# Output projection of the prompt attention: two row tiles together, by seven block products

### Which function is being tuned?

```python
def _gated_out(o, gate, w_out):
    return (o * jax.nn.silu(gate)) @ w_out
...
y_p = y_p + _gated_out(_att_prompt(q, k, v, iq, iw, ik), gate, att_w_out[l])
```

### What does the change do?

Two row tiles (a11, a12: the halves of the first tile's turned rows; a21, a22: of the second) are multiplied by the four 512x512 blocks of `wo` with seven block products of four matmuls each, where eight were used. Weight sums T1, T2, T4 and b22 - b12 are made once on GpSimd, T1 ahead of the first gating. Row sums S1, S2, a11 - a21 and S4 are made per pair on GpSimd (of the last pair on VectorE). VectorE and GpSimd add the products into the residual rows. The pairs are projected at tiles 2, 4 and 6, h = 5, and after the loop. Of the steps of the score search 36 stay in the loop and two stand in the last pair. The row tiles are stored in pairs, the last two behind the barrier. The new buffers lie in the space of `xnT`.

```diff
-NX_P, NX_B = 55, 93
+NX_P, NX_L, NX_B = 55, 91, 93
...
+    ORDER = ("11", "S2", "S1", "12", "S3", "S4", "22")
+    LAST_ORDER = ("11", "12", "S2", "S1", "S3", "S4", "22")
...
-            if (h == Y_AT and 1 <= i) or s == NH:
-                uses.append(("y", i - 1 if s < NH else NB - 1))
+            if (h == Y_AT and i in (2, 4, 6)) or s == NH:
+                uses.append(("y", i // 2 - 1))
...
+            def sums(p):                                  # GpSimd
+                pool.wait_ge(tp_evac, turned(("og", 2 * p + 1)))
+                if p >= 1:
+                    pool.wait_ge(prod, 7 * p)
+                link(pool.tensor_tensor(S1, a21, a22, ALU.add))
+                pool.tensor_tensor(S2, S1, a11, ALU.subtract)
+                pool.tensor_tensor(a21, a11, a21, ALU.subtract).then_inc(s_ok, 1)
+
+            def rows_out(p):
...
+                pool.wait_ge(u1_ok, p + 1)
+                pool.tensor_tensor(part(a, 1), part(a, 1), uv, ALU.add).then_inc(px12, 1)
+                if p < PAIRS - 1:
+                    pool.wait_ge(s_ok, p + 1)
+                    pool.wait_ge(prod, made(p, "S2"))
+                    pool.tensor_tensor(S2, a12, S2, ALU.subtract).then_inc(s4_ok, 1)
+                pool.wait_ge(u2_ok, p + 1)
+                pool.wait_ge(c22_ok, p + 1)
+                pool.tensor_tensor(part(b, 1), part(b, 1), uv, ALU.add)
+                pool.tensor_tensor(part(b, 0), part(b, 0), uv, ALU.add).then_inc(pxu2, 1)
...
-            for k in range(LAST_HALF):
+            pool.wait_ge(once, 32)
+            link(pool.tensor_tensor(T1, b12, b11, ALU.subtract))
+            gated(0)
+            gated(1)
+            pool.tensor_tensor(T2, b22, T1, ALU.subtract).then_inc(t_ok, 1)
+            gated(2)
+            gated(3)
+            sums(0)
+            pool.tensor_tensor(b12, b22, b12, ALU.subtract).then_inc(t_ok, 1)
+            pool.wait_ge(t_ok, 2)
+            pool.tensor_tensor(T4, T2, b21, ALU.subtract).then_inc(t_ok, 1)
+            for k in range(4, LAST_HALF):
                 gated(k)
+                if k % 4 == 0:
+                    rows_out(k // 4 - 1)
+                if k % 4 == 3:
+                    sums(k // 4)
...
-            def out_proj(i):
...
+            def product(p, name):                         # TensorE
+                last = p == PAIRS - 1
...
+                elif name == "S3":
+                    pe.wait_ge(u1_ok, p + 1)
+                    pe.wait_ge(t_ok, 2)
+                    dst, left, right, first, end = bank(p, 1), a21, b12, True, True
+                elif name == "S4":
+                    pe.wait_ge(c22_ok, p + 1)
+                    pe.wait_ge(s4_last if last else s4_ok, 1 if last else p + 1)
+                    dst, left, right, first, end = bank(p, 2), S2, b22, False, True
+                else:
+                    pe.wait_ge(c11_ok, p + 1)
+                    pe.wait_ge(t_ok, 3)
+                    dst, left, right, first, end = bank(p, 0), a22, T4, True, True
+                for k in range(4):
+                    ins = pe.matmul(dst, left[:, k, :], right[:, k, :], start=(first and k == 0), stop=(end and k == 3), skip_group_check=True)
+                ins.then_inc(prod, 1)
...
-                return (0.5 * i + 0.28 if i >= 3 and hc < NH - 3 else 0.0) + (13.9 if i >= 1 and h == Y_AT else 0.0)
+                return (0.5 * i + 0.28 if i >= 3 and hc < NH - 3 else 0.0) + (18.0 if i in (2, 4, 6) and h == Y_AT else 0.0)
...
+                if i in (2, 4, 6) and h == Y_AT:          # VectorE
+                    p = i // 2 - 1
+                    a, b, c = (min(first + k, end) for k in (1, 2, 3))
+                    between(dve, first, a)
+                    part1(p)
+                    between(dve, a, b)
+                    out22(p)
+                    out11(p)
+                    between(dve, b, c)
+                    part2(p)
+                    out12(p)
+                    out21(p)
+                    first = c
+                between(dve, first, end)
```

More of the change, by code:

```diff
@@ L1203, in prompt_attend @@
     LR = 3
-    OG_AT, Y_AT, RES_AT = 3, 4, 5
+    OG_AT, Y_AT = 3, 6
+    PAIRS = NB // 2
+    ORDER = ("11", "S2", "S1", "12", "S3", "S4", "22")
+    LAST_ORDER = ("11", "12", "S2", "S1", "S3", "S4", "22")
     SQUARE_AT, NORM_AT = 3, 6
@@ L1218, in prompt_attend @@
         pT = sb("pT_blk", [P, 2, NB, P])
-        ogT = sb("ogT_blk", [P, H, P])
+        room = keep["xnT"][:].rearrange("p k n -> p (k n)")
+        ogT = [sb("ogT_blk", [P, H, P])[:], room[:, 7680:8704].rearrange("p (h q) -> p h q", h=H)]
+        T1, T2, T4 = (room[:, 2048 * k:2048 * (k + 1)].rearrange("p (h n) -> p h n", h=4) for k in range(3))
+        S1, S2 = (room[:, 6144 + 512 * k:6144 + 512 * (k + 1)].rearrange("p (h q) -> p h q", h=4) for k in range(2))
+        uv = room[:, 7168:7680]
+        half1, half2 = slice(0, 4), slice(4, 8)
+        b11, b12, b21, b22 = (wo[:, hh, 512 * c:512 * (c + 1)] for hh in (half1, half2) for c in range(2))
+        a11, a12, a21, a22 = (ogT[t][:, hh, :] for t in range(2) for hh in (half1, half2))
         ring = ctx.enter_context(nc.psum_tensor("ring", [P, 2, SEQ], F32))
@@ L1235, in prompt_attend @@
         y_ok = sem("y_ok")
+        prod, t_ok, s_ok, s4_ok, s_last, s4_last, p1_ok, u1_ok, u2_ok, c11_ok, c12_ok, c22_ok, px12, pxu2 = (
+            sem("yp_" + t) for t in ("prod", "t_ok", "s_ok", "s4_ok", "s_last", "s4_last", "p1_ok", "u1_ok", "u2_ok", "c11_ok", "c12_ok", "c22_ok", "px12", "pxu2"))
         exp_ok = sem("p_ok")
@@ L1267, in tiles, with made, bank, blocks_before @@
             return hc // H + 1
+        def made(p, name):
+            return 7 * p + (ORDER if p < PAIRS - 1 else LAST_ORDER).index(name) + 1
+        def bank(p, k):
+            return ring[:, at["y", p] % 2, 512 * k:512 * (k + 1)] if k < 2 else ops[:, 0, :]
+        def blocks_before(hc):
+            return sum(H * i + Y_AT <= hc for i in (2, 4, 6))
+        def part(t, c):
+            return x[:, t % 2, 512 * c:512 * (c + 1)]
         def turned(t):
@@ L1294, in _ @@
                 if i + 2 < NB:
-                    sp.wait_ge(ring_done, at["l", i * H + H - 1] + 1)
+                    sp.wait_ge(ring_done, i * H + H)
                     load_q(i + 2)
@@ L1298, in _ @@
                     load_gate(i + 2)
[L1299 to L1310, removed]
+                if i % 2 == 1 and i < NB - 1:
+                    sp.wait_ge(y_ok, i // 2 + 1)
+                    for t in (i - 1, i):
+                        sp.dma_start(d["y1_d"][rows(t), :], x[:, t % 2, :]).then_inc(y_out[t % 2], 16)
+                    if i == 1:
+                        sp.wait_ge(heads_out[0], 16 * (4 * (NT // 2 + 1) + 1))
+                    for t in (i - 1, i):
+                        sp.wait_ge(y_out[t % 2], 16 * (t // 2 + 1))
+                        load_x(t + 2)
+                        if t < 2:
+                            sp.dma_start(nxt[:, t, :], d["y1_d"][rows(t), :]).then_inc(x1_in[t], 16)
                 if i == NORM_AT - 2:
@@ L1314, in _ @@
                     sp.dma_start(keep["w_z0"][:], d["dn_w_in"].rearrange("l (k p) n -> p (l k) n", p=P)[:, :, CONV:CONV + 512]).then_inc(env["stores"]["wz_in0"], 16)
+            env["last_rows"] = x
         @block.gpsimd
@@ L1319, in _ @@
             link(pool.memset(mhalf[:], -0.5))
+            def sums(p):
[6 more added lines that the diff above has]
+            def rows_out(p):
+                a, b = 2 * p, 2 * p + 1
+                for t in (a, b):
+                    pool.wait_ge(xb_in[t % 2], 16 * (p + 1))
+                pool.wait_ge(u1_ok, p + 1)
[8 more added lines that the diff above has]
+                pool.tensor_tensor(part(b, 0), part(b, 0), uv, ALU.add).then_inc(pxu2, 1)
             def gated(k):
@@ L1342, in _ @@
                     rms(1)
+            rows_out(PAIRS - 1)
         @block.tensor
@@ L1380, in weigh @@
                     pe.wait_ge(o_taken, hc - 1)
+                if hc % 2 == 0 and blocks_before(hc):
+                    pe.wait_ge(c12_ok, blocks_before(hc))
                 for k in range(tiles(hc)):
@@ L1390, in turn_out @@
                 turn(("og", i), og[:, i % 2, :], H)
-            def out_proj(i):
[L1393 to L1400, removed]
+            def product(p, name):
+                last = p == PAIRS - 1
+                if name == "11":
+                    claim(("y", p))
+                    pe.wait_ge(tp_evac, turned(("og", 2 * p if last else 2 * p + 1)))
+                    dst, left, right, first, end = bank(p, 0), a11, b11, True, False
+                elif name == "S2":
+                    pe.wait_ge(s_last if last else s_ok, 1 if last else p + 1)
+                    pe.wait_ge(t_ok, 1)
+                    dst, left, right, first, end = bank(p, 1), S2, T2, True, True
+                elif name == "S1":
+                    pe.wait_ge(o_taken, NH if last else H * (2 * p + 2) + Y_AT - 1)
```

(96 more changed lines are left out.)

### What did one profiled run look like?

The page is one execution under the profiler, slowest core; times in us unless marked ns, Lnnn a source line. Parts: engine busy times, 40 slices in busy tenths (PEclk is TensorE's granted clock), DMA queues, the critical chain, the costliest instruction groups (busy, mean ns, idle before and its releaser), DMA issues. The chain is left out here.

```text
span 1822.7 us, 26873 instructions
## 1 busy us (share of the span) xinstructions
PE 1698.6 (93%) x10109; PEld 969.8 (53%) x10109; DVE 1263.3 (69%) x2081; ACT 763.5 (42%) x1812; POOL 528.4 (29%) x632
## 2 busy tenths in 40 slices
PE   8988999999999999999999949999997879999999
PEld 6534434444446666664444424444444667767775
DVE  2399869999987799974775434535644778777673
ACT  2367877873134434332212312223212555645551
POOL 2502200000102111001246766767531512222320
PEclk9999999999999999999999979999998869999999
DMA  7406340100134212103215435455469543444321
GB/s 225 133 1 233 138 142 15 58 29 29 58 133 168 84 56 104 35 12 131 82 58 138 150 113 158 140 155 159 136 231 380 169 149 90 106 125 104 97 57 58
DMA packets 164024, 211.35 MB, mean 116 GB/s; under 512 B 45576, under 2 KB 114720, under 8 KB 163872
## 3 DMA queue, kind: packets, MB, share of 16 engines
q1 hardware_dynamic: 121912, 153.62, 25.9%
q0 software_dynamic: 16896, 50.35, 9.0%
q10 hardware_dynamic: 25088, 5.66, 1.5%
HBM read 165.86 MB, written 43.74 MB: 115 GB/s over the span
## 5 line engine op out<-in xcount | busy, mean ns | idle before, releaser
L2211 POOL DMA_INDIRECT home<-in_cache_v,rowidx x128 | 131.4, 1027 | 67.0 <-issue 36.0
L1578 POOL DMA_INDIRECT scores<-in_cache_k,rowidx x128 | 133.1, 1040 | 57.6 <-issue 34.6
L1189 DVE MAX8 top_v<-scores 128x8 f32<-128x4100 f32 x32 | 141.6, 4426 | 0.4
L1191 DVE FIND_INDEX8 top_i<-top_v,scores 128x8 uint32<-128x4100 f32 x32 | 141.5, 4423 | 0.0
L1193 DVE MATCH_REPLACE8 scores<-top_v,scores 128x4100 f32<-128x4100 f32 x32 | 141.2, 4413 | 0.0
L186 ACT ACTIVATE junk_topk_h<-key_mask,bs_cand 128x640 f32<-128x640 f32 (+1 forms) x104 | 102.0, 983 | 31.8 <-DVE bs_cand L196 25.8
L965 PE MATMUL acc<-w_out_att,xnT 128*128 128x512 f32 x256 | 112.7, 593 | 0.0
L1399 PE MATMUL ring<-w_out_att,ogT_blk 128*128 128x512 f32 x256 | 111.4, 593 | 1.0 <-ACT ogT_blk L1432 0.9
L965 PE MATMUL acc<-w_kvq,xnT 128*128 128x512 f32 x256 | 111.4, 593 | 0.0
L3600 PE MATMUL PY<-home,ogT_dn 128*128 128x512 f32 x224 | 101.7, 595 | 0.0
L2339 PE MATMUL acc_ch<-w_out_s,weight_sums 128*128 128x512 f32 x176 | 81.2, 603 | 14.3 <-DVE u_ch L2557 12.6
(11 more groups left out here) (560 smaller groups left out, 3583.0 us busy)
## 6 DMA issues: line engine op xcount, KB each, us to landing
S_s<-in_dn_w_in SPq DMA_DIRECT2D x24, 512.0 KB
qkv_d<-y_ch SPq DMA_DIRECT2D x24, 512.0 KB
qkv_t<-qkv_d SPq DMA_DIRECT2D x8, 1536.0 KB, 7.9
home<-in_dn_w_in SPq DMA_DIRECT2D x5, 2048.0 KB, 14.1
x<-in_x_all SPq DMA_DIRECT2D x8, 512.0 KB
w_kvq<-in_att_w_in SPq DMA_DIRECT2D x2, 2048.0 KB
qT_d<-qTb SPq DMA_DIRECT2D x8, 512.0 KB, 2.7
gate_d<-sgate SPq DMA_DIRECT2D x8, 512.0 KB, 3.1
```

The lines of the kernel that those rows point to most:

```text
L1189: link(dve.max(v, scores[:]))
L1191: dve.max_index(top_i[:, 8 * r:8 * r + 8], v, scores[:])
L1578: pool.indirect_dma_start(rows[:, j % KR, c, :], None, ck, bass.IndirectOffsetOnAxis(ap=idx[:, c, query(j):query(j) + 1], axis=0)).then_in ...
L2211: pool.indirect_dma_start(vg[:, j % VR, c, :], None, cv, bass.IndirectOffsetOnAxis(ap=rowidx[:, c, query(j):query(j) + 1], axis=0)).then_i ...
```

### How long did it take before?

| | us |
|---|---|
| median of 3 executions (lowest to highest) | 1823.47 (1816.7 to 1824.03) |
| profiled execution, own time | 1824.53 |
| its span in the trace | 1822.7 |
| TensorE busy in the span | 1698.6 (93%) |
| VectorE busy | 1263.3 (69%) |
| ScalarE busy | 763.5 (42%) |
| GpSimd busy | 528.4 (29%) |

### Faster or slower?

Change in run time: +1.3%.

The kernel after the change took 1846.88 us (median of 9 executions, 1837.86 to 1861.37), the kernel before 1823.23 us (median of 10). The ratio is 1.0134, with a 95% interval of 1.0100 to 1.0168. The profiled execution of after took 1838.75 us.

What follows compares the result with a forecast made beforehand. TensorE was taken to bound the prompt attention, with VectorE close behind. 13.9 us saved, less 9 us at the start, less 5 us for VectorE, came to about nothing: 1822 us, range 1811 to 1833.

Steps and rivals of the forecast that it cites:

- The saving: Output projection: seven block products for eight cut TensorE's time from 111.4 to 97.5 us, saving 13.9 us.
- The stand at the start: Stage start: GpSimd waits for output weights and sums them before its first gating, so TensorE stands about 9 us.
- The prediction's slower ending: Start's stand drops TensorE's clock and VectorE's lumps stall each pair 4 us more: near 1836 us, chance of slower 0.20.
- VectorE's share: From tile 3 on, VectorE becomes the later engine by some 4 us, counted as 5 us since scans come in lumps.
- A second step: Barrier behind the attention stage: it hands on the 13.9 us saved on the path that sets the stage's end.

Runs made afterwards that it cites:

- both edits: Changed kernel with the first two gatings ahead of the weight sum and without twelve replace passes in the loop: 1825.78 us, ratio 0.9990 to the kernel before.

### Why was the prediction wrong?

The forecast was no change, 1822 us: 13.9 us saved on TensorE, less 9 us for a stand at the start, less 5 us because VectorE becomes the later engine, and nothing behind the barrier that ends the stage. Measured were 1846.88 us, 24 us more than before. In the traces the stage itself grew by 10.7 us: VectorE cost 15.6 us, the start 9.0 us, the projections gave back 13.5 us and the end of the stage 0.5 us. The other 13 us of the medians' difference are not in the stage.

**The saving was right.** TensorE's time in the projection fell from 111.4 to 97.1 us, and inside the pairs the products follow each other without waits: each pair in the loop took 24.2 us, seven products of 3.5 us.

**The stand at the start was right.** GpSimd waits for the output weights and sums them before it gates the first tile. TensorE stood for 9.8 us, and the first three tiles grew by 9.0 us. With this late gating alone put into the kernel before they grew by 9.0 us too.
The GPSIMD Engine Reference of the Trainium skill, section 3.1 (Elementwise), gives 4497 ns on GpSimd and 2293 ns on VectorE for a two-input addition of 2048 float32 a partition. The trace agrees: 4496 ns for this sum, and 2291 ns for one of that shape on VectorE in the next stage.

The prediction's slower ending wanted two things: that the stand drops TensorE's clock, and that VectorE stalls each pair for 4 us more. The clock did drop: from 551.3 to 561.6 us, during the stand, it was at the lower of its two levels (1.2 GHz). But that is cheap here. Over the stage TensorE was busy at that level for 9.9 us instead of 6.6 us; in the kernel before with the late gating, 1.8 us at that level made a projection 0.9 us longer, so an estimated 1.7 us, part of the sums above.

**The step that failed is VectorE's share: put at 5 us, it cost 15.6 us and is the main cause of the longer stage.** The prediction counted VectorE's idle time as one sum, 3.1 us in 40 or about 15 us in all, let the longer work fill it, and added 1 us because the passes of the score search come in lumps of 4.4 us. The idle time was not filled. Busy time from the first logits of tile 3 to the last projection (PE, PEld, DVE, ACT, POOL; DVE is VectorE), before, after, and after without twelve of the passes:

```profile
sum 216.50, PE 211.07 PEld 142.63 DVE 195.58 ACT 88.04 POOL 26.30; mean PE 42.21 PEld 28.53 DVE 39.12 ACT 17.61 POOL 5.26
```
```profile
sum 235.20, PE 218.35 PEld 144.94 DVE 213.41 ACT 87.48 POOL 58.59; mean PE 43.67 PEld 28.99 DVE 42.68 ACT 17.50 POOL 11.72
```
```profile
sum 218.30, PE 213.38 PEld 143.37 DVE 161.34 ACT 88.09 POOL 58.49; mean PE 42.68 PEld 28.67 DVE 32.27 ACT 17.62 POOL 11.70
```

VectorE's work grew by 17.8 us and the stretch by 18.7 us (15.6 us of it outside the projections), so VectorE was idle for 20.9 us before and for 21.8 us after. One part of the growth is that the count was over the whole loop, 36 passes instead of 38. But the passes are spread in proportion to the room that the code sees, and the room moved. Before, each of tiles 1 and 2 had a projection and took passes (five in all). Now the first pair's projection, though it belongs to tile 2, is issued behind the first logits of tile 3. Counted from there, VectorE runs 36 passes instead of 33, in tiles 3 to 7, one after the other, 7, 4, 8, 6 and 11 instead of 5, 6, 7, 7 and 8, beside three pairs and not two.

The other part is where the passes stand. Before, each of these tiles had a projection, and VectorE was busy in all five for 69.0 of 69.7 us. Now only tiles 3, 5 and 7 have one, at their start; there VectorE waits for the pair's products and is idle for 11.7 of 72.7 us, and between the pairs it is full until the last heads of tile 7, which leave it idle for 8 us. Tiles 4 and 6 of the kernel after, which have no projection (PE, PEld, DVE, ACT, POOL; clock, DMA share, GB/s):

```profile
622.60:646.80 24.20, 22.84 (x155) 18.24 (x155) 24.13 (x26) 15.45 (x43) 8.19 (x7) 1.00 0.14 44
```
```profile
701.10:735.10 34.00, 31.94 (x202) 24.24 (x201) 33.86 (x28) 19.52 (x47) 9.20 (x8) 1.00 0.08 27
```

Without their projections tiles 3 to 7 grew by 1.9, 1.4, 3.3, 2.4 and 6.7 us. How it looks late in tile 7, behind the last pair of the loop (timeline of after: start, duration, engine, and in brackets the idle time before; `lm<-ring` is the masking of a head, `nmx_blk` its maximum, MAX8 one pass of the search):

```profile
797.49 1.28 DVE L1579 CUSTOM_DVE_ANT_0 lm<-ring,key_mask,q_scale 128x1024 f32<-128x1024 f32 x1
...
798.70 4.43 DVE L1189 MAX8 top_v<-scores 128x8 f32<-128x4100 f32 x1
...
803.16 1.28 DVE L1579 CUSTOM_DVE_ANT_0 lm<-ring,key_mask,q_scale 128x1024 f32<-128x1024 f32 x1
...
804.49 1.15 ACT L1514 ACTIVATE lm<-lm,nmx_blk 128x1024 f32<-128x1024 f32 x1 [3.30 <-DVE nmx_blk L1579]
...
805.78 1.07 ACT L1522 COPY pT_blk<-tp_blk 128x512 f32<-128x512 f32 x2
...
806.51 1.17 PE L1432 MATMUL tp_blk<-ident,lm 128*128 128x128 f32 x8 [2.82 <-ACT pT_blk L1522]
```

A head's masking comes 5.7 us after the one before it, because a whole pass stands between them; ScalarE waits 3.3 us for it, its copies come late, and TensorE stands for 2.8 us. The view of waits names ScalarE for TensorE's wait; the pass on VectorE is two steps behind it.

That VectorE's passes are the cause, runs without twelve of them show: the changed kernel's tiles 3 to 7 shrank by 16.8 us and its median from 1846.9 to 1826.7 us, while the kernel before gained 2.2 us there and nothing in the median. Without them the two kernels differ by 1.0 us in these tiles, not 15.6. With the first tile gated ahead of the sum, and nothing else changed, the median was 1839.6 us. How much is due to the three passes and the additions that came in, and how much to the places of the passes, was not separated: no run moved passes without taking them out.

**A second step failed, and its cause stays open.** The forecast took the barrier to hand the stage's gain or loss on one for one. The stage grew by 10.7 us in the trace, the medians differ by 23.6 us. With both losses taken out (gating first and twelve passes less) the stage is 13.0 us shorter than before, and still the median, 1825.8 us, is that of the kernel before. In the traces the difference lies behind the barrier, in instructions that the change doesn't touch. That part took 990.2, 992.8 and 992.9 us in three traces of the kernel before and its near copies, 997.0 to 1004.6 us in four with the pairs, and 1003.6 us in the kernel before with the late gating alone. (The profiled execution of after was 8 us faster than the median, so some 6 us of the 13 are in no trace.) One part is seen: the last two row tiles are stored there instead of one, and the weights that are loaded behind the stores arrive 1.1 us later after the barrier. The rest is spread over both later stages.

Longer waits of TensorE are not the main part of it. Busy time and clock behind the barrier, before and then after (the same columns):

```profile
832.60:1822.70 990.10, 904.73 (x6712) 536.93 (x6712) 587.27 (x1201) 344.68 (x812) 410.54 (x447) 0.96 0.46 137
```
```profile
840.00:1837.00 997.00, 912.65 (x6712) 540.93 (x6712) 589.30 (x1201) 345.05 (x812) 412.70 (x447) 0.95 0.46 137
```

TensorE's idle time there is 85.4 us before and 84.3 us after; it is busy for 7.9 us longer with the same 6712 recorded matmuls. It was busy at the lower level of its clock for 60.5 us before and 72.7 us after, 86.3 us in the kernel before with the late gating and 95.8 us in the changed kernel with both edits, and in the last two it was idle for no more than 82.6 us. If half of the added time is lost, as in the projection above, that is an estimated 6 of the 7 us in after, 13 of 13 us with the late gating, and more than the 11 us with both edits. With gating first alone and with fewer passes alone it is 3 and 7 of the 11 and 14 us; there waits of TensorE are 4 and 3 us. These are readings of one trace each, and near the lower end the ranges touch: in the kernel before with fourteen more semaphores, which nothing uses, TensorE was busy at the lower level for 68.7 us, and this part took 992.9 us. Over all executions the clock points the same way: the changed kernel had 0.963 (median share of full) against 0.970 before, and within one kernel the slower ones have the lower clock (0.958 at 1861.37 us, 0.966 at 1837.86 us). Why the clock is lower in instructions that are the same stays open. Those semaphores, which moved the places of later ones as the change does, did not bring it about.

### What carries over to other kernels?

Work removed from the engine that bounds a stage is worth only what the next engine leaves free, and free time in one place does not serve another. So compare the second engine's busy time with the new length of the first's tile by tile, and not over the stage: here VectorE was full in tiles 4 and 6 (24.13 of 24.20 us, 33.86 of 34.00 us) and stood idle for 11.7 us inside the pairs. Work that fills gaps has to be placed anew when a change moves the gaps, or taken to another stage. And preparation for later work does not belong ahead of what the bounding engine needs next: 4.5 us of sums and a wait for their data made TensorE stand for 9.8 us, and with the order turned the stand was gone and the stage 6.6 us shorter.

### What did the runs show of the hardware?

The same small transfers landed later in the changed kernels. The last stage writes 8 KB pieces to scratch memory; the view of transfers (KB each, median us from issue to landing) in the kernel before, and in the changed kernel with gating first and twelve passes less:

```profile
blk_d<-decay ACTq DMA_DIRECT2D x32, 8.0 KB, 1.8
```
```profile
blk_d<-decay ACTq DMA_DIRECT2D x32, 8.0 KB, 2.6
```

The four changed kernels have 2.4 to 2.6 us here, the four built on the kernel before 1.8 or 1.9 us, and VectorE's wait for the data read back from them is 16.4 to 17.3 us in these and 20.4 to 20.9 us in the changed ones. Nothing in this stage differs in the program, and the reason was not found. It is not what makes the part behind the barrier longer everywhere: the kernel before with the late gating has 1.8 us here and took 1003.6 us behind the barrier.
